# Attention's first projection tiles between the pieces of the last retention head

## The diff under test

Retention's code becomes a set of functions for the engines of the attention's block, so one block holds retention, prompt attention and decode. In the ninth retention round the attention's tile n stands where a retention tile would, and the places of the pieces move to after tiles 2 to 6. ScalarE splits the attention's first weights right behind the last retention tile. The turning of the last m goes behind the first tile of the attention's second round. Buffers are laid out so that the attention's weights and projected values lie over retention buffers that are free by then: mean, variance, root and its reciprocal share one tile, the squares lie in the q/k tile instead of the rotated one, and the turned m is written over m; so the gate product of a head waits for the store of the head before.

```diff
-def retention_block(nc, e, a):
+def retention_stage(nc, e, a, ctx):
...
+    var = sd = rs = mean
     xc = o
+    sq = qk[:].rearrange("p t a f -> p t (a f)")
+    mt = m[:].rearrange("p t c -> p (t c)")[:, 0:T]
...
+    places = [Places(TURN_M_AT, TURN_AT, TURN_AT + 1, TURN_AT + 2, TT - 1)] * H + [Places(2, 3, 4, 5, 6)]
...
     def gate_gain(q):
             if q > 0:
-                pool.wait_ge(mb.written(use_m_s), mb.written_by(q - 1, use_m_s))
+                pool.wait_ge(out_stored.sem, out_stored.at(q, 0))
...
             if r < H:
                 pool_split(pool, e, r, RW)
+            else:
+                after.split(pool)
             gate_gain(r - 1)
...
                 if r < H:
                     pe_tile(pe, e, r, n, RW)
+                else:
+                    after.tile(pe, n)
-                if n == TURN_M_AT and r > 1:
+                if n == places[r].turn_m and r > 1:
                     turn_m(r - 2)
                 if r > 0:
-                    if n == TURN_AT:
+                    if n == places[r].turn:
                         turn(r - 1)
-                    if n == TURN_AT + 1:
+                    if n == places[r].scores:
                         add_states(r - 1)
                         scores(r - 1)
...
-        turn_m(H - 1)
+        return lambda: turn_m(H - 1)
...
                     act_tile(act, e, r, n, RW, split=r + 1 < H)
+                else:
+                    after.tile(act, n)
+                if r == H - 1 and n == TT - 1:
+                    after.split(act)
...
         root(H - 1)
-        store_m(H - 1)
         act.wait_ge(state_stored.sem, state_stored.at(H, 0))
+        return lambda: store_m(H - 1)
...
 def fox_stage(nc, e, a, ctx, retention):
     def tensor(pe, decode, retention_turned):
-        for r in range(pairs + 1):
+        for r in range(1, pairs + 1):
             for n in range(TT):
                 if r == 1 and n == 0:
+                    retention_turned()
                     pe.wait_ge(masks_ready.sem, masks_ready.at(0, 3))
...
+                ret_vector(dve)
                 final = fox_vector(dve, Decode(first=first, forget=forget))
```

More of the change, by code:

```diff
@@ L632 @@
 TURN_M_AT, TURN_AT = 3, 5
+GAP = 2 * KD * (4 * P - RW)
 FORGET_VECTOR_STEPS = 9
@@ L644, in load_weights, with alloc_weights @@
         sp.dma_start(dst, src).then_inc(e.counts.all["raw_weights_landed"].sem, 16)
-def alloc_weights(nc, e, ctx, width):
+def alloc_weights(nc, e, ctx, width, gap=None):
     e.whi = ctx.enter_context(nc.sbuf_tensor(f"whi{e.n_alloc}", [P, KD, width], F32R))
     e.wlo = ctx.enter_context(nc.sbuf_tensor(f"wlo{e.n_alloc}", [P, KD, width], F32R))
+    if gap is not None:
+        gap()
     e.pb = ctx.enter_context(nc.sbuf_tensor(f"projected{e.n_alloc}", [P, TT, width], F32))
@@ new lines, with __init__, wait_sample, wait_outputs @@
+class Places:
+    def __init__(self, turn_m, turn, scores, sample, out):
+        self.turn_m, self.turn, self.scores, self.sample, self.out = turn_m, turn, scores, sample, out
+class RetentionEnd:
+    def __init__(self, banks, use_out, use_state_s, sample_sum, gate_taken):
+        self.banks, self.use_out, self.use_state_s, self.sample_sum, self.gate_taken = (
+            banks, use_out, use_state_s, sample_sum, gate_taken)
+    def wait_sample(self, eng, q):
+        eng.wait_ge(self.sample_sum.sem, self.sample_sum.at(q, 1))
+    def wait_outputs(self, eng, q):
+        u = self.use_out[1]
+        eng.wait_ge(self.banks.written(u), self.banks.written_by(q, u))
+        for u in self.use_state_s:
+            eng.wait_ge(self.banks.read(u), self.banks.read_by(q, u))
+        eng.wait_ge(self.gate_taken.sem, self.gate_taken.at(q, 1))
@@ L1224, in fox_weights, with fox_stage @@
             for i, first in enumerate((O_FQ, O_FK, O_FV, O_FG))]
-def fox_stage(nc, e, a, ctx):
+def fox_stage(nc, e, a, ctx, retention):
     c = e.counts
@@ L1267, in fox_stage @@
     va = sb("va", [P, 2, NT, P])
+    gate = sb("gate", [P, NT, P])
     k_both = sb("k_both", [P, SEQ], F32R)
@@ L1273, in fox_stage @@
     top = sb("top", [P, 2, NT])
-    gate = sb("gate", [P, NT, P])
     gt = sb("gt", [P, SEQ])
@@ L1306, in sync, with constants @@
     def sync(sp, decode):
-        sp.dma_start(causal_in[:], a["c_causal"]).then_inc(cst.sem, 16)
-        for i in range(4):
-            g = a["qnorm"] if i < 2 else a["knorm"]
-            sp.dma_start(gqk[:, i, :], g[0].partition_broadcast(P)).then_inc(cst.sem, 16)
+        def constants():
+            retention.wait_outputs(sp, H - 1)
+            sp.dma_start(causal_in[:], a["c_causal"]).then_inc(cst.sem, 16)
+            for i in range(4):
+                g = a["qnorm"] if i < 2 else a["knorm"]
+                sp.dma_start(gqk[:, i, :], g[0].partition_broadcast(P)).then_inc(cst.sem, 16)
         def store_kv(q):
@@ L1334, in sync @@
                 decode.log_forgets(sp)
+            if q == 0:
+                constants()
             store_kv(q)
@@ L1351, in extras @@
             pool.memset(qa[:, :, :, MAX:P], 0.0).then_inc(extras_ready.sem, 1)
-        pool.memset(e.pb[:, 0, :], 0.0).then_inc(e.pb_cleared.sem, 1)
-        pool_split(pool, e, 0, FW)
+        retention.wait_outputs(pool, H - 1)
         pool.memset(ka[:, :, :, MAX:MAX + 2], 1.0).then_inc(cleared.sem, 1)
@@ L1363, in gpsimd, with tensor @@
             extras(q)
-    def tensor(pe, decode):
+    def tensor(pe, decode, retention_turned):
         def turn(q, half):
@@ L1631, in vector, with scalar @@
         return final
-    def scalar(act, decode):
+    def scalar(act, decode, retention_turned):
         def root(q):
@@ L1707, in exponentials @@
                                scale=SCALE).then_inc(mb.read(u), 1)
-        act_split(act, e, 0, FW)
-        act.wait_ge(e.pb_cleared.sem, e.pb_cleared.at(0, 1))
+        root(0)
         act.wait_ge(cleared.sem, cleared.at(0, 4))
-        for r in range(pairs + 1):
+        prepare(0)
+        for r in range(1, pairs + 1):
             for n in range(TT):
+                if r == 1 and n == 1:
+                    retention_turned()
                 if r < pairs:
@@ L1741, in scalar, with first_act, split, tile @@
                         exponentials(r - 1, 1, middle, len(pieces))
-            if r == 0:
-                root(0)
             if r < pairs:
                 prepare(r)
-    return ob, sync, gpsimd, tensor, vector, scalar
+    def first_act():
+        def split(act):
+            act_split(act, e, 0, FW)
+        def tile(act, n):
+            if n == 0:
+                act.wait_ge(e.pb_cleared.sem, e.pb_cleared.at(0, 1))
+            act_tile(act, e, 0, n, FW, split=True)
+        return Next(split, tile)
+    def first_pool():
+        def split(pool):
+            retention.wait_sample(pool, H - 1)
+            pool_split(pool, e, 0, FW)
+            retention.wait_outputs(pool, H - 2)
+            pool.memset(e.pb[:, 0, :], 0.0).then_inc(e.pb_cleared.sem, 1)
+        return Next(split, None)
+    def first_pe():
+        return Next(None, lambda pe, n: pe_tile(pe, e, 0, n, FW))
+    return ob, (first_act(), first_pool(), first_pe()), sync, gpsimd, tensor, vector, scalar
 GROUPS = NPG // PG
@@ L1819, in attention_block @@
     with ExitStack() as ctx:
+        with ExitStack() as retention:
+            er = e.twin()
+            ret_end, ret_sync, ret_gpsimd, ret_tensor, ret_vector, ret_scalar = retention_stage(nc, er, a, retention)
+            e.n_alloc = er.n_alloc
         with ExitStack() as fox:
-            fox_ob, fox_sync, fox_gpsimd, fox_tensor, fox_vector, fox_scalar = fox_stage(nc, e, a, fox)
+            fox_ob, (first_act, first_pool, first_pe), fox_sync, fox_gpsimd, fox_tensor, fox_vector, fox_scalar = fox_stage(
+                nc, e, a, fox, ret_end)
         e.layer.close()
@@ L1966, in first_keys @@
                         load_keys(n)
+                ret_sync(sp)
                 fox_sync(sp, Decode(log_forgets=load_log_forgets, constants=load_constants, first_keys=first_keys))
@@ L1985, in split_values @@
                                        ALU.subtract).then_inc(v_lo_pool.sem, 1)
+                ret_gpsimd(pool, first_pool)
                 fox_gpsimd(pool)
@@ L2124, in between @@
                             forget_suffix(pe, x)
-                fox_tensor(pe, between)
+                fox_tensor(pe, between, ret_tensor(pe, first_pe))
                 pe.wait_ge(cst.sem, cst.at(0, 16 * 5))
@@ L2370, in between @@
                                            ACT.Copy).then_inc(ct_hi.sem, 1)
-                fox_scalar(act, between)
+                fox_scalar(act, between, ret_scalar(act, first_act))
                 for u in range(UNITS * (DB - 1) + HEADS_AT + 3):
@@ L2816, in build @@
                        lambda sp: load_weights(sp, e, retention_weights(e, a, 0)))
-            retention_block(nc, e, a)
             e.layer = layer
```

940 lines of the change are left out of this document (467 added, 473 removed).

## The computation

```python
def retention_chunk(S_prev, qkv):          # per head, chunks of 128 tokens
    scores = jnp.einsum('blhd,bmhd->bhlm', qf, kf) * decay[None]
    intra = jnp.einsum('bhlm,bmhe->blhe', scores, vf)
    cross = jnp.einsum('blhd,bhde->blhe', qf, S_prev) * ...
    S_new = jnp.exp(lg * L)[None, :, None, None] * S_prev + jnp.einsum('blhd,blhe->bhde', kdec, vf)
    return S_new, intra + cross
...
def even_output(x, o_fox, o_ret, fg, rg, g_ret, w_out):
    a = o_fox.astype(x.dtype).reshape(B, L, W_FOX) * jax.nn.silu(fg)
    r = layer_norm(o_ret.astype(x.dtype), g_ret).reshape(B, L, W_RET) * jax.nn.silu(rg)
    m = jnp.concatenate([a, r], axis=-1)
    return x + jnp.einsum('blc,cd->bld', m, w_out)
```

## The kernel as it stood

| | |
|---|---|
| time, median of 3 | 2511.13 us (2507.7 to 2516.65) |
| profiled execution: time, span | 2513.05 us, 2510.9 us |
| mean granted clock of TensorE | 0.939 |
| TensorE busy | 2261.5 us (90%) |
| VectorE, ScalarE, GpSimd busy | 38%, 37%, 26% |
| eighth of 40 slices (439 to 502 us), PE busy and clock | 0.6 and 0.6 |

### Profiler output for the unedited kernel

How to read it: one execution, slowest core, us unless ns; L and a number is a source line. 1 busy time by engine, 2 the same in 40 slices (tenths; PEclk the granted TensorE clock), 3 DMA queues, 4 the chain that set the end, 5 groups by cost and what they waited for, 6 DMA issues and landing times. The chain is left out here.

```text
span 2510.9 us, 31012 instructions
## 1 busy us (share of the span) xinstructions
PE 2261.5 (90%) x11248; PEld 1827.4 (73%) x11248; DVE 962.7 (38%) x1497; ACT 925.4 (37%) x1455; POOL 646.3 (26%) x390
## 2 busy tenths in 40 slices
PE   6999999688999788999999489799999999995999
PEld 5999999566777666666766268577777788874687
DVE  3335454504745756777776310301021132111000
ACT  4233332123533434777776320331124433333200
POOL 1231221021211000455555552022112211113520
PEclk8999999689999888999999689889999999997999
DMA  5122232012201114999998353423221332214531
GB/s 153 29 53 53 54 76 55 26 46 51 60 1 43 29 67 155 326 314 313 306 310 297 90 178 109 138 73 138 72 91 53 107 103 70 70 37 140 153 100 52
DMA packets 258377, 288.06 MB, mean 115 GB/s; under 512 B 70538, under 2 KB 169740, under 8 KB 258124
## 3 DMA queue, kind: packets, MB, share of 16 engines
q1 hardware_dynamic: 240986, 252.84, 32.7%
q10 hardware_dynamic: 17266, 33.59, 3.7%
HBM read 246.09 MB, written 41.32 MB: 114 GB/s over the span
## 5 line engine op out<-in xcount | busy, mean ns | idle before, releaser
L226 PE MATMUL bank<-whi,x_hi 128*128 128x512 f32 (+1 forms) x1536 | 590.0, 384 | 24.7 <-POOL wlo L206 19.5
L228 PE MATMUL bank<-wlo,x_hi 128*128 128x512 f32 (+1 forms) x1536 | 578.2, 376 | 0.0
L230 PE MATMUL bank<-whi,x_lo 128*128 128x512 f32 (+1 forms) x1536 | 577.3, 376 | 0.0
L226 PEld LDWEIGHTS bank<-whi,x_hi 128*128 128x128 f32 x1536 | 291.7, 190 | 85.8 <-issue 20.0
L230 PEld LDWEIGHTS bank<-whi,x_lo 128*128 128x128 f32 x1536 | 291.8, 190 | 41.3
L228 PEld LDWEIGHTS bank<-wlo,x_hi 128*128 128x128 f32 x1536 | 292.5, 190 | 39.2 <-issue 0.7
L259 ACT ACTIVATE projected<-bank 128x512 f32<-128x512 f32 (+1 forms) x160 | 92.1, 576 | 614.5 <-PE bank L230 576.3
L1984 POOL TENSOR_TENSOR dec_v_lo<-dec_v,dec_v_hi 128x1024 fp32r<-128x1024 f32 x96 | 236.2, 2484 | 224.6 <-ACT dec_v_hi L2330 224.6
L206 POOL TENSOR_TENSOR wlo<-wraw,whi 128x512 fp32r<-128x512 f32 (+1 forms) x192 | 228.3, 1222 | 24.7 <-ACT whi L199 24.7
L2150 DVE TENSOR_TENSOR dec_kt_lo<-bank,dec_kt_hi 128x512 fp32r<-128x512 f32 x256 | 170.7, 685 | 104.0 <-ACT dec_kt_hi L2320 103.5
L2320 ACT ACTIVATE dec_kt_hi<-bank 128x512 fp32r<-128x512 f32 x256 | 150.6, 597 | 109.5 <-PE bank L2010 98.2
(11 more groups left out here) (335 smaller groups left out, 3337.4 us busy)
## 6 DMA issues: line engine op xcount, KB each, us to landing
dec_k<-cache_k SPq DMA_DIRECT2D x256, 256.0 KB, 4.0
dec_v<-cache_v SPq DMA_DIRECT2D x256, 256.0 KB, 4.4
wraw<-w_in_even SPq DMA_DIRECT2D x32, 512.0 KB, 6.8
wraw<-w_in_odd SPq DMA_DIRECT2D x16, 1024.0 KB, 8.8
gv<-projected ACTq DMA_DIRECT2D x4, 2304.0 KB, 8.1
gm_v<-gv SPq DMA_DIRECT2D x8, 1152.0 KB, 6.0
m<-gm_mt ACTq DMA_DIRECT2D x8, 1056.0 KB, 4.1
wraw<-w_in_odd SPq DMA_DIRECT2D x4, 2048.0 KB, 8.4
```

Source lines behind the costliest of these rows:

```text
L226: pe.matmul(bank[:, 0:width], e.xhi[:, k, c:c + P], e.whi[:, k, 0:width], start=(k == 0), stop=False)
L228: pe.matmul(bank[:, 0:width], e.xhi[:, k, c:c + P], e.wlo[:, k, 0:width], start=False, stop=False)
L230: mm = pe.matmul(bank[:, 0:width], e.xlo[:, k, c:c + P], e.whi[:, k, 0:width], start=False, stop=(k == KD - 1))
```

## Forecast, written ahead of the run

TensorE was taken to bound the kernel nearly everywhere, but not where the change acts. Tiles 51.4, head-6 products 4.1 and pieces 12 make 67.5, plus 3 waits: 114.2 becomes about 70; net gain about 43, 2468 us, between 2455 and 2485.

## Timing with the edit

The edit saved 1.3% of the run time.

The changed kernel took 2478.8 us (median of 4, 2476.48 to 2482.04) against 2511.28 us before (median of 4): 32.5 us less, ratio 0.9874 with a 95% interval of 0.9861 to 0.9886. The profiled execution took 2480.07 us, span 2478.2 us, mean granted clock 0.951 (before 0.939).

The account below looks back on a forecast made before the run.

Parts of the forecast that it names:

- Nine tiles, 51.4 us: Attention's nine projection tiles, put into TensorE's waits: taken at their old 51.4 us, the first at GpSimd's pace.
- Pieces, 12 us at full clock: Other retention work on TensorE after head 6's products: about 25 us at half clock, counted as 12 at full clock.
- Waits, 3 us: TensorE waits because ScalarE takes head 6's square root only after tile 2: 3 us added.
- The preparation of the first pair, 5 us later relative to the last tile, 4 given back: VectorE's first head pair: about 5 us later for head 7's norm, some 4 regained as GpSimd's split is mostly over.
- The new wait of the gate product for the store of m: In every round, has most of a round of slack; given nothing.
- The way to a slower kernel that the forecast named: Gate product's wait reaching TensorE each round: eight times 7 us against 43 gained, 2524 us; slower had chance 0.02.

## Review

### Why the prediction was right, and where its terms were off

The forecast was 43 us less (2468 us) because nine attention projection tiles would fill waits of TensorE. The kernel became 32.5 us faster. Direction and mechanism held, and the time lay in the range; the gain was sized a third too large.

In what follows the pieces are TensorE's work for the last retention heads: the turn of m, the turn of q and k, states and scores, the sample's products, the outputs. The tiles are the nine of the attention's first projection, counted from 0, and the preparation is VectorE's work on the first head pair behind tile 8, which TensorE waits for.

**The main cause of the measured outcome.** The last retention head's pieces and the switch to the attention's block no longer leave TensorE idle. From head 6's output products to the end of the attention's ninth projection tile TensorE needed 114.2 us before and 82.7 after, 31.5 us less; 3.2 are lost again at the preparation, and the other 4.4 of the profiled difference lie in places that vary between executions. The gain has three parts, separated by undoing them. With one joined block but the nine tiles behind the pieces and the split of their weights late, the kernel took 2495.9 us, 17.0 less than the kernel before measured beside it: the norm and turn of head 7 and the restart of the block left TensorE's path, and the gap before the first tile fell from 17.6 to 3.6 us. With the split early too it took 2491.1 us, another 4.8. Only the rest, 12.3 us, comes from standing between the pieces. (The parts add to 34.1 and not 32.5 because the kernel before had a median of 2512.87 us beside these runs and 2511.28 beside the changed kernel.) The profiled executions, one of each kernel, give nearly the same shares: from head 6's outputs to the end of the preparation 133.9 us before, 121.2 in the joined block alone, 115.0 with the split early, 105.6 interleaved, so the parts are 12.7, 6.2 and 9.4. So the interleaving is about a third of the gain; the joined block, with the late turn of the last m that belongs to it, and the early split are the rest, which the forecast counted with it in one sum.

**Nine tiles, 51.4 us.** This term was too small. They took 58.3 us (82.7 less 4.0 for head 6's outputs, 4.0 of wait and 16.4 of pieces). The first took 11.0 us: GpSimd's split, which paces it, needed 12.19 us where it had needed 9.95, since its last two subtractions ran beside VectorE's norm of head 6 and took 2.39 and 2.38 us instead of 1.3. Three others met a low clock: tile 1 took 7.0 us, tile 3 took 6.4 and tile 6 took 7.6, against 5.4 at full clock (a matmul of 512 columns has 0.39 us in the rows at 2.4 GHz and 0.63 at 1.2).

**Pieces, 12 us at full clock.** Also too small: 16.4 us (turn of m 1.9, turn of q and k 1.1, states and scores 4.0, sample 5.3, outputs 4.0). The step that failed was to halve what the pieces took in the kernel before, as if they had stood at half clock throughout. Without the last turn of m they took 24.6 us there, but from 479 to 481 us the clock was granted in full. The kernel before shows their full-clock time directly, in each earlier head whose pieces met no low clock: 1.1, 1.1, 4.0, 4.1 and 4.0, 14.4 us in all. For the sample's products, head 4 at full clock and then head 7:

```profile
333.52 1.96 PE L890 MATMUL bank<-projected,ret_kd_own 32*64 32x128 f32 x16
...
335.74 1.93 PE L903 MATMUL bank<-ret_state_in,ret_qd_own 64*32 64x128 f32 x16
...
480.45 2.65 PE L890 MATMUL bank<-ret_projected,ret_kd_own 32*64 32x128 f32 x16 [0.21 <-issue]
...
483.59 3.62 PE L903 MATMUL bank<-ret_state_in,ret_qd_own 64*32 64x128 f32 x16
```

So 2.4 of the missing 4.4 us are the halving. The other 2.0 are the clock, which was not full throughout in the changed kernel either: 0.8 at the turn of m behind TensorE's wait, and 1.2 at the sample, where the clock was granted at 0.85 from 500 to 510 us and the products with the state took 3.10 us for 16.

**Waits, 3 us.** Close: 4.0 us, and in the place named. Head 6's square root stood on ScalarE behind tile 2. Moving only that root one tile ahead gave 2474.1 us, 4.7 less.

**The preparation of the first pair, 5 us later relative to the last tile, 4 given back.** Both halves came about, and both were larger. VectorE began the preparation 10.5 us behind tile 8 instead of 1.4, 9.1 later, and needed 12.3 us for it instead of 18.3, 5.9 less: 3.2 lost against 1 forecast. The squares were freed from GpSimd's split (7.87 to 2.29 us), but the split now hit another product with two SBUF inputs, head 7's m times its centred outputs: 11.00 us, where the same instruction took 1.35 us for the seven other heads. With the tiles behind the pieces that product took 1.35 us again and the squares 7.90. The cost moved with the split. The Trainium skill, "SBUF — State Buffer", section "Who interferes with whom", says that a VectorE instruction with two SBUF inputs contends with a GpSimd instruction that reads SBUF, and that a `tensor_reduce` never does; the trace agrees with both: of the norm of head 6, which ran beside a split too, the subtraction and the square took 2.40 and 2.30 us instead of 1.36, and the reductions in front of them and behind them 1.35, as they always do.

**The new wait of the gate product for the store of m cost nothing.** This was right. Between 100 and 440 us TensorE is busy all the time in both kernels, and head 6's outputs began 1.9 us earlier, not later. The way to a slower kernel that the forecast named, this wait reaching TensorE in every round, did not occur. In the last round GpSimd's gate product for head 7 did stand behind such a store (24.18 us idle, until 485.90), but VectorE took its result only at 528.00.

By sum: 6.9 us too little for the tiles, 4.4 for the pieces, 1.0 for the waits and 2.2 at the preparation make 14.5; some 4 us came back in the earlier start (1.9) and behind the preparation (2.5), which no run separates from the scatter of profiled spans. That leaves the 10 to 11 us by which the forecast gained too much. Without these 4 us, which no term of the forecast has, the time would have been near 2483 us, close to the upper end of the range (2485).

### What to carry to other kernels

When stages are joined, price two things apart: what no longer has to end before the next stage starts, and what can be put between its pieces; here the first was nearly half of the gain and needed no interleaving. Work put between the pieces of a dependent chain delays the chain's small steps on every in-order engine: put a short operation that others wait for (here a square root of 0.3 us) ahead of the evacuation of the next big tile, not behind it. When a stage runs at a low clock, don't halve its time but look for the same work at full clock in the trace. When an operation leaves a collision, ask what takes its place.

### What the runs showed of the hardware

VectorE can be held up by a run of GpSimd instructions as a whole, and not only by one of them. The product that took 11.00 us started at 528.00, 0.2 us behind the first of eight subtractions of about 1.25 us each that followed each other without a gap, and it ended 1.2 us behind the last. Beside the split before that one, whose subtractions had no gaps either, the two engines took turns instead:

```profile
449.07 12.19 POOL L206 TENSOR_TENSOR wlo<-wraw,whi 128x512 fp32r<-128x512 f32 x8 [9.13 <-ACT whi L199]
```

```profile
455.40 2.40 DVE L1088 TENSOR_TENSOR ret_o<-ret_o,ret_mean 128x1152 f32<-128x1152 f32 x1
457.82 2.30 DVE L1091 TENSOR_TENSOR ret_qk<-ret_o 128x1152 f32<-128x1152 f32 x1
```

VectorE's first step ended at 457.79, 1.2 us behind the subtraction that ended at 456.57, and the subtraction behind it took 2.39 us. With the split behind head 7's outputs, the very product that took 11.00 us took 2.28. The Trainium skill, "SBUF — State Buffer", section "SBUF: two separate sides", calls the shared port pair an exclusive lock held for the whole instruction; by that rule alone a product would be expected to wait for one subtraction. The trace agrees with it where the engines took turns; the product of 11.00 us waited for all eight. What decides between the two was not found.

TensorE's clock fell while its busy time was 10.00 us of 10. In the changed kernel it was granted at 0.85 from 500 to 510 us and 0.81 from 510 to 520; by single microseconds it was full up to 506, 0.50 from 507 to 513 and full again from 514. What ran when it fell were the sample's small products, and the next tile's matmuls took 0.63 us apiece instead of 0.39:

```profile
503.82 0.39 PE L230 MATMUL bank<-whi,x_lo 128*128 128x512 f32 x1
504.14 1.96 PE L931 MATMUL bank<-ret_projected,ret_kd_own 32*64 32x128 f32 x16
506.03 0.40 PE L942 MATMUL bank<-ret_projected,ret_sc_s 32*32 32x128 f32 x2
506.36 3.10 PE L944 MATMUL bank<-ret_state_in,ret_qd_own 64*32 64x128 f32 x16
...
510.41 0.63 PE L230 MATMUL bank<-whi,x_lo 128*128 128x512 f32 x1
```

With the root early, 500 to 510 us shows 0.83 in the same place. The kernel before has it too, without any idle time of TensorE near it: for five of the seven heads whose sample's products stand between projection tiles (heads 0, 1, 3, 5 and 6) the clock fell to 0.50 during these products or right behind them, at 123, 177, 283, 389 and 444 us, and the next tile took 5.5 to 5.9 us; for heads 2 and 4 it stayed full, and that tile took 4.4. So the fall goes with the small products, and not each time. Whether they themselves lower the clock was not tried apart.
